# A new order for the input projection, and VectorE copies a third of the turned attention weights out of PSUM

## The chip, the cores and the metric

The kernel is one program on one core of a Trainium2 chip. The metric is device time in microseconds (us); each figure is that of one execution, or the median of several. Matrix products run on TensorE, elementwise work on VectorE (DVE in the profile), ScalarE (ACT) and GpSimd (POOL); SyncE (SP) issues most of the DMAs. Each engine works through its own list of instructions in order and waits on semaphores where the program says so.

## The reference

One step of a decoder layer, for a prompt of 1024 tokens and a sample group of 8 x 4 = 32 tokens; D = 1024, all in float32.

```python
sh1, sc1, g1, sh2, sc2, g2 = split(silu(c) @ w_ada + b_ada, 6)     # a 1024 x 6144 weight
h = rmsnorm(x, norm_mix) * (1 + sc1) + sh1
q, k, v, ca, cg = split(h @ w_in, 5)            # each 512 columns; w_in is 1024 x 2560
q, k = rmsnorm per head of 64 (q_norm, k_norm);  glu = ca * sigmoid(cg)
z = q @ k.T / 8 + bias;  keep = sigmoid(-z)     # 8 heads, strictly causal
a = sigmoid(z) * (product of keep over the keys between);  att = a @ v
cv = silu(layernorm(depthwise_conv(glu, width 31) + b))            # 512 channels, causal
x = x + g1 * (concat(att, cv) @ w_out)
x = x + g2 * moe(rmsnorm(x) * (1 + sc2) + sh2)  # 16 experts in 4 groups, top 2
```

Keys, values (before attention) and the last 30 rows of glu are outputs too. The sample tokens attend also to 1024 cached keys, read by a page table.

## The kernel before

**Start.** SP loads c, a row of biases, x tile 0 and then w_ada. The columns of w_ada for shift 1 and scale 1 come early, in two halves of the 1024 columns (`ada_early(hf, w)`, hf the half, w shift or scale). TensorE forms the rows of a half, turns them (`turn_rows(hf)`), and VectorE puts them into `modT`. ScalarE squares an x tile with a sum (`square_x`), VectorE forms the variance (`var_x`), GpSimd the power -1/2 (`rstd_x`), and ScalarE scales the tile into `hrow` (`norm_x`). TensorE turns the tile in eight blocks of 128x128 (`turn_h`), and ScalarE copies the blocks out of PSUM with the modulation applied, into `hT` (`evac_hT`, L975). Only tile 0 is turned before the first modulation half.

**Projection.** The 1024 tokens are 8 tiles of 128; the 32 sample tokens are a ninth. For each tile TensorE forms five chunks of 512 columns, in the order ca, cg, q, k, v (`CHUNKS = (3, 4, 0, 1, 2)`), each 8 products of a turned 128x128 block with 128x512 of w_in, two records each (L1441 for tile 0, L1461 for the others). Banks 0, 1, 3 and 4 take them; v shares bank 4 with cg. A product of 128x512 has the tokens on the output's partitions. So VectorE forms the gate row by row (L1977), TensorE turns its four blocks (`turn_post`, L1368) and ScalarE copies them into `glu_x` (L1000), which has channels on the partitions. For q and k ScalarE squares (L1050), VectorE sums and forms the variance (L1984, L1988), GpSimd takes the power (L800), VectorE scales (L2002), GpSimd multiplies by the norm weights (L808); TensorE turns them (`turn_post`, L1376), ScalarE copies, SP stores them turned. Between chunks TensorE takes one block of the rest of w_ada (`ada_late`, L1316). The sample's projection (`sample_chunks`, L1402) is last.

**Convolution.** 31 taps, each a multiply-add of VectorE over `glu_x` into `cvT`. In the projection the taps have 256 columns (two tiles) and two channel blocks alternate: `conv_part(t, part)` puts 16, 4 and 11 taps between the three steps of tile t's norms (L1954, L1957). The last 256 columns are left for attention: `conv_tap` (L2110, L2113), four channel blocks a tap, one or two taps at the end of each cycle, five taps behind the last. Five taps of another pair come in cycles 9 to 13.

**Attention.** 16 cycles. A cycle c is two units of 128 queries for a pair of heads, in three parts 3c, 3c+1 and 3c+2 of up to 512 keys; parts 3c+2 have 128, 256, 384 and 512 keys in turn, so four cycles make a group that repeats. For each part and each of the two heads: TensorE forms scores (L1495, L1501), ScalarE the two sigmoids (`keeps` L1090, `sigs` L1103), VectorE a running product (`scan`, L2062) and the weights (`weigh`, L2072), TensorE turns the weights in blocks of 128 (`turn_a`, L1523), ScalarE copies them out of PSUM into `aT` (`evac_aT`, L1113), TensorE forms the values (`values`, L1535). Part 3c-1 is turned at the beginning of cycle c. Between them lie pages of cached keys (L1545 turned, L1123 copied by ScalarE) and the sample's own attention (L1558, L1578). The two banks of turned blocks (4 and 5) are used in the order `ROUND`, and TensorE waits for the copy two places back (`turn_bank_free`).

**End of attention.** The LayerNorm over the first 512 columns (`ln_center` L2119, `ln_sum2` L2125, `ln_eps`, `ln_diag`, `ln_scale` L2182, `ln_swish` L2162 and L2165) is on VectorE among the last cycles and taps; the output product's first part (attention's channels, L1652) is TensorE's work beside it, and its second part (the convolution's) waits for `ln_done`. The mixture of experts follows, from 640 us on.

VectorE's order in a cycle before:

```python
for cy in range(CYCLES):
    scan(3 * cy);  (stick_s(b) in odd cycles);  weigh(3 * cy)
    scan(3 * cy + 1);  (evac_a_s or evac_o_s);  weigh(3 * cy + 1)
    scan(3 * cy + 2);  weigh(3 * cy + 2);  taps
```

Of the kernel before, what the change touches and what calls it, by code (L numbers as in the profile page):

```python
# [38 lines left out]
def decoder_step(nc, x_prompt, x_sample, cache_k, cache_v, state_conv, page_table, c_prompt, c_sample,  # L39
# [62 lines left out]
    with ctx:  # L102
# [79 lines left out]
        glu_t = mid[:, 3072:4096].rearrange("p (s n) -> p s n", s=2)  # L182
# [11 lines left out]
        G0 = NCH * GX  # L194
        glu_s = low[:, G0:G0 + NCH * DB * SX].rearrange("p (c b n) -> p c b n", c=NCH, b=DB)
# [59 lines left out]
        def small(*shape):  # L255
# [7 lines left out]
            if len(shape) == 3:  # L263
# [16 lines left out]
        r_maskb = sb("r_maskb", [P, (NT + 1) * E], BF16)[:, :]  # L280
# [34 lines left out]
                 "v_in dve_c pool_c").split()  # L315
# [19 lines left out]
        MM_ALL = NCHUNK * NTP + 1  # L335
        counted = {"hT_sb": 2 * NT, "mm_chunk": MM_ALL, "post_ps": 3 * NT}
# [6 lines left out]
        x_in = [sem(f"x_in{i}") for i in range(2)]  # L343
        kv_st = [sem(f"kv_st{i}") for i in range(2)]
# [16 lines left out]
        CHUNKS = (3, 4, 0, 1, 2)  # L361
        N_CONST = 16

        LN_AT = {1: 0, 2: 3}

        MODS_DONE = (3, 5, 7, NT)

        def late_chunk(t, n):

            q = NCHUNK * (t - 1) + n  # L370
            w, k = divmod(q, KD + 1)
            return w * KD + k if 1 <= t < NTP and k < KD else None
# [40 lines left out]
        def subs_before(u):  # L413

            return sum(k < u for k, _, _ in SUB)

# [18 lines left out]
        def _(sp):  # L435
# [30 lines left out]
            def load_w_in(k):  # L466
                sp.dma_start(w_in_sb[:, k, :], w_in[0, k * P:(k + 1) * P, :]).then_inc(w_in_in[k], 16)

            def load_first_x(t):
                sp.dma_start(xt[:, t % 2, :], xp[t * P:(t + 1) * P, :]).then_inc(x_in[t % 2], 16)  # L470
# [13 lines left out]
            load_first_x(1)  # L484
            for k in range(KD // 2, KD):
                load_w_in(k)
            sp.wait_ge(S["h_ready"], 1)
            load_first_x(2)
# [18 lines left out]

            sp.wait_ge(S["modT_ps"], 2)
            for n in range(NLBUF):
                load_late(n)  # L510


            def load_x(t):
                s = t % 2
# [3 lines left out]
                elif t == NTP:  # L518
                    sp.dma_start(xt[0:NS, s, :], xs).then_inc(x_in[s], 16)
# [2050 lines left out]
```

## Time and profile before

| | us |
|---|---|
| median of 3 runs | 1232.38 |
| lowest, highest | 1232.27, 1235.27 |
| span of the profiled execution | 1233.3 |
| TensorE busy in it | 1154.7 |
| VectorE, ScalarE, GpSimd busy | 600.7, 336.7, 254.3 |
| DMA | 253.37 MB |

The page gives the profiled execution's span and no time of its own beside it; the span lies between the lowest and the highest run. A span counts from the first to the last instruction. An engine's busy time is the union of its records, so overlapped instructions count once. A line of a timeline that ends in "x16" is sixteen records merged; what stands in brackets is the idle time before it and who ended it. A float32 product of 128x512 is two records.

### The profile page before, as it was taken

To read this page: it belongs to the slowest core of one execution; us is meant where nothing else is said; L and a number is where in the kernel's file an instruction comes from. 1 tells how busy PE (TensorE), PEld (TensorE's weight loads), DVE (VectorE), ACT (ScalarE), POOL (GpSimd) and SP (SyncE) were. 2 spreads that over 40 slices of the span, in tenths; PEclk is the share of its full clock that TensorE was granted. 3 is DMA by queue.
4 is the path that set the end of the run, shared out by engine and by line. 5 is a ranking of instruction groups with operands and counts; after the bars stand their busy time and mean duration, and the time that the engine had idled before them with its cause. 6 is when DMAs were issued, how large, how long until landed. Compare 5 with 4: busy or idle time off the path is not lost.

```text
span 1233.3 us, 19314 instructions
## 1 busy us (share of the span) xinstructions
PE 1154.7 (94%) x6769; PEld 540.8 (44%) x6769; DVE 600.7 (49%) x1161; ACT 336.7 (27%) x713; POOL 254.3 (21%) x312
## 2 busy tenths in 40 slices
PE   6999999999989899998999966999999999999996
PEld 4444444444446666665444433333333333333332
DVE  0010867786779999997965357111211211212212
ACT  2132221222138888887212221000000000000000
POOL 2011101221049600000100001123222222232322
PEclk9999999999999999999999986999999999999998
DMA  9843333322347465645833246996789878976663
GB/s 359 332 144 103 103 103 107 97 88 86 90 155 259 142 210 170 205 138 210 311 117 110 91 150 237 375 380 244 262 283 326 312 243 281 367 233 240 219 221 119
DMA packets 115859, 253.37 MB, mean 205 GB/s; under 512 B 15054, under 2 KB 29518, under 8 KB 114760
## 3 DMA queue, kind: packets, MB, share of 16 engines
q1 hardware_dynamic: 94241, 208.42, 48.6%
q0 software_dynamic: 17568, 39.35, 9.1%
q10 hardware_dynamic: 3984, 4.72, 1.1%
q8 instruction: 41, 0.67, 0.2%
q14 instruction: 25, 0.20, 0.0%
HBM read 399.77 MB, written 39.22 MB: 356 GB/s over the span
## 4 chain that ended last, share of the span: by engine, by line
PE 83%; DMA 5%; ACT 4%; issue 4%; DVE 3%; SPq 0%; ACTq 0%; POOL 0%; POOLq 0%; DVEq 0%
PE bank L1784 20%; PE bank L1461 20%; PE bank L1798 10%; PE bank L1652 8%; PE bank L1441 3%; PE bank L1495 2%; PE bank L1535 2%; PE bank L1545 2%; PE bank L1523 2%; PE bank L1774 2%; PE bank L1316 1%; DMA big<-in_w_up_dram 1%; DMA big<-in_w_down_dram 1%; PE bank L1558 1%; ACT mid L1123 1%
## 5 line engine op out<-in xcount | busy, mean ns | idle before, releaser
L1784 PE MATMUL bank<-big,mid 128*64 128x512 f32 x1232 | 283.1, 600 | 2.2 <-DMA big<-in_w_up_dram 1.7
L1461 PE MATMUL bank<-big 128*128 128x512 f32 x560 | 249.2, 598 | 0.1
L1461 PEld LDWEIGHTS bank<-big 128*128 128x128 f32 x560 | 103.7, 190 | 131.2 <-issue 131.2
L1784 PEld LDWEIGHTS bank<-big,mid 128*64 128x64 f32 x1232 | 87.1, 138 | 161.4 <-issue 160.5
L1957 DVE SCALAR_TENSOR_TENSOR cvT<-low,cw,cvT 128x256 f32<-128x256 f32 x360 | 156.9, 510 | 0.0
L1798 PE MATMUL bank<-big,mid 128*64 128x512 f32 x608 | 133.8, 592 | 1.2 <-DMA big<-in_w_down_dram 1.2
L2062 DVE TENSOR_TENSOR_SCAN big<-big 128x513 f32<-128x513 f32 (+4 forms) x96 | 90.2, 978 | 8.2 <-ACT big L1090 8.1
L2485 DVE TENSOR_TENSOR xt<-xt,bank 128x512 f32<-128x512 f32 x20 | 13.8, 688 | 148.5 <-ACT xt L1258 148.5
L2504 DVE TENSOR_TENSOR mid<-bank,low 128x512 f32<-128x512 f32 x38 | 24.5, 686 | 120.0 <-PE bank L1798 79.9
L1798 PEld LDWEIGHTS bank<-big,mid 128*64 128x64 f32 x608 | 44.0, 137 | 87.8 <-issue 87.8
L800 POOL TENSOR_TENSOR st<-st,mhalf 128x16 f32<-128x16 f32 (+1 forms) x9 | 25.2, 2801 | 252.6 <-DVE st L1988 243.9
L1253 ACT ACTIVATE mid<-bank 128x512 f32<-128x512 f32 x20 | 11.9, 597 | 209.2 <-PE bank L1774 209.2
L1652 PE MATMUL bank<-mid,cvT 128*128 128x512 f32 x128 | 56.6, 596 | 1.1 <-DVE cvT L2165 1.1
L899 POOL DMA_INDIRECT out_dram<-mid,o_col x19 | 19.1, 1004 | 184.8 <-DVE mid L2506 184.8
L1652 PE MATMUL bank<-mid,big 128*128 128x512 f32 x128 | 56.9, 596 | 0.0
L1090 ACT ACTIVATE big<-bank,nbb 128x512 f32<-128x512 f32 (+3 forms) x96 | 50.8, 585 | 17.0 <-PE bank L1501 12.1
L1523 PE MATMUL bank<-identf,big 128*128 128x128 f32 x288 | 45.8, 286 | 8.5 <-ACT big L1113 3.3
L2072 DVE TENSOR_TENSOR big<-big 128x512 f32<-128x512 f32 (+3 forms) x96 | 53.3, 592 | 0.4
L1103 ACT ACTIVATE big<-bank,bb 128x512 f32<-128x512 f32 (+3 forms) x96 | 51.2, 600 | 0.0
L2113 DVE SCALAR_TENSOR_TENSOR cvT<-low,cw,cvT 128x256 f32<-128x256 f32 x120 | 50.7, 487 | 0.0
L1270 ACT ACTIVATE mid<-bank 128x512 f32<-128x512 f32 x19 | 11.3, 597 | 139.7 <-PE bank L1791 139.7
L975 ACT ACTIVATE big<-bank,low 128x128 f32<-128x128 f32 x64 | 23.3, 465 | 91.4 <-PE bank L1355 56.8
(341 smaller groups left out, 1349.7 us busy)
## 6 DMA issues: line engine op xcount, KB each, us to landing
big<-in_w_gate_dram SPq DMA_DIRECT2D x42, 2048.0 KB
big<-in_w_up_dram SPq DMA_DIRECT2D x41, 2048.0 KB
big<-in_w_down_dram SPq DMA_DIRECT2D x41, 2048.0 KB
low<-in_w_ada_dram SPq DMA_DIRECT2D x32, 512.0 KB, 4.2
low<-in_cache_v_dram SPq DMA_DIRECT2D x64, 256.0 KB
big<-in_w_in_dram SPq DMA_DIRECT2D x8, 1280.0 KB, 17.1
xt<-in_x_prompt_dram SPq DMA_DIRECT2D x16, 512.0 KB, 4.7
mid<-in_w_ada_dram SPq DMA_DIRECT2D x8, 1024.0 KB, 13.9
```

The costliest lines, as they stand in the source:

```text
L1090: nc.scalar.activation(keep[w][h][:, first:first + n], bank[:, 2 * (i % 2) + h, 0:n], ACT.Sigmoid, scale=-(HD ** -0.5), bias=nbb[:, 2 * pa ...
L1103: nc.scalar.activation(sig[w][h][:, b0 * P:b1 * P], bank[:, 2 * (i % 2) + h, 0:n], ACT.Sigmoid, scale=HD ** -0.5, bias=bb[:, 2 * pair + h: ...
L1441: mm = pe.matmul(bank[:, cc, :], hT[:, 0, k, :], w_in_sb[:, k, cc * 512:(cc + 1) * 512], start=(k == 0), stop=(k == KD - 1))
L1461: mm = pe.matmul(bank[:, 4 if cc == 2 else cc, :], hT[:, s, k, :], w_in_sb[:, k, cc * 512:(cc + 1) * 512], start=(k == 0), stop=(k == KD - 1))
L1523: mm = pe.transpose(bank[:, TURN_BANK["a", 2 * i + h], (kb - b0) * P:(kb - b0 + 1) * P], sig[u % 2][h][:, kb * P:(kb + 1) * P], identf[:, :])
L1652: mm = pe.matmul(bank[:, 2 * (t % 2) + cc, :], cat[:, k % NPAIR, t * P:(t + 1) * P], w_out_sb[:, k, cc * 512:(cc + 1) * 512], start=(k == ...
L1784: mm = pe.matmul(bank[half, 2 * s + w, :], xgT[:, s, k, half], moving, start=(k == 0), stop=(k == KD - 1))
L1798: mm = pe.matmul(bank[half, 6 + w, :], actT[:, s, k, half], wd_sb[:, x, k, w * 512:(w + 1) * 512], start=(k == 0), stop=(k == KF - 1))
L1957: c.put(V.scalar_tensor_tensor(out, src, cw[:, ch, tap:tap + 1], out, ALU.mult, ALU.add))
L2062: V.tensor_tensor_scan(kept, kept, kept, 1.0, ALU.mult, ALU.bypass).then_inc(S["scan_done"], 1)
L2072: V.tensor_tensor(sig[w][h][:, b0 * P:b1 * P], sig[w][h][:, b0 * P:b1 * P], keep[w][h][:, first + b0 * P:first + b1 * P], ALU.mult).then_i ...
L2113: c.put(V.scalar_tensor_tensor(out, x, cw[:, ch, tap:tap + 1], out, ALU.mult, ALU.add))
```

## The change

- x tiles are normalised in place, and four are turned at the start (`GT = 4`); `hT` holds four tiles (512 tokens) side by side. ScalarE copies tiles 0 and 2 of the first group, VectorE 1 and 3. Tile t+3 is turned in tile t's turn later on.
- ca and cg are formed with the channels on the partitions: a 128x128 block of w_in is the stationary operand and 512 tokens move (`glu_piece`). VectorE forms the gate straight into `glu_x`, 512 columns at a time. The turns of the gate and ScalarE's copies are gone; the last 30 columns are turned back once for the output.
- Order on TensorE: gate of tokens 0 to 511; q, k, v of tiles 0 to 4; gate of tokens 512 to 1023; q, k, v of tiles 5 to 7; the sample. q and k alternate between banks 0, 1 and 2, 3; v has bank 4, the late w_ada blocks bank 7.
- w_in is loaded in two parts, the gate's columns first.
- All taps are in the projection and have 512 columns (`CONV`, `GLU_CONV`), the last 16 instructions around the sample's gate and norms. Attention and LayerNorm have no taps.
- In attention VectorE copies part 3c-1 (L1113 before), behind `weigh(3c)`, and part 47 behind the last `ln_sum2`. ScalarE copies the other two parts of a cycle.

```diff
-        hrow = big[:, A0:A0 + 2 * D].rearrange("p (s n) -> p s n", s=2)
-        hT = big[:, A0 + 2 * D:A0 + 4 * D].rearrange("p (s k n) -> p s k n", s=2, k=KD)
+        GT = 4
+        NGRP = NTP // GT
+        GW = GT * P
+        hT = big[:, A0:A0 + KD * GW].rearrange("p (k n) -> p k n", k=KD)
+        sq_x = sb("sq_x", [P, D])
...
+        GLU_BANK = (((3, 0), (4, 5), (2, 6), (3, 7)), ((2, 3), (0, 1), (2, 3), (0, 1)))
+        QK_BANK, V_BANK, LATE_BANK = (0, 2), 4, 7
...
@@ SP
-            load_first_x(0)
+            load_x(0)
+            load_x(1)
             load_early(0, 0, 0)
             load_early(0, 0, 1)
+            load_x(2)
+            load_x(3)
             load_early(0, 1, 0)
             load_early(0, 1, 1)
             for k in range(KD // 2):
-                load_w_in(k)
+                load_w_conv(k)
             for w in range(2):
                 for kh in range(2):
                     load_early(1, w, kh)
-            load_first_x(1)
             for k in range(KD // 2, KD):
-                load_w_in(k)
+                load_w_conv(k)
...
+            for i in range(KD // 2):
+                load_w_qkv(i)
...
+                if t == GT + 1:
+                    for p in range(piece(GT, 2) + 1, piece(GT + 1, 0)):
+                        next_late(p)
...
@@ ScalarE
+            for t in (0, 2):
+                square_x(t)
+                square_x(t + 1)
+                norm_x(t)
+                norm_x(t + 1)
+            for hf in range(2):
+                evac_hT(0, hf)
+                evac_hT(2, hf)
+            for c in range(NCH):
+                gate_glu(0, c)
...
                 if c >= 1:
-                    evac_aT(3 * c - 1)
                     evac_o(2 * c - 2)
...
@@ TensorE
+            for t in range(GT):
+                turn_h(t, 0)
+            ada_early(0, 0)
+            ada_early(0, 1)
+            turn_rows(0)
+            pe.wait_ge(S["hT_sb"], 2)
+            pe.wait_ge(S["hT_dve"], 2)
+            for w in range(2):
+                glu_piece(0, 0, w, 0, KD // 2)
+            turn_h(0, 1)
+            turn_h(1, 1)
+            for w in range(2):
+                glu_piece(0, 1, w, 0, KD // 2)
+            ada_early(1, 0)
+            ada_early(1, 1)
+            glu_piece(0, 2, 0, 0, 2)
+            turn_rows(1)
+            glu_piece(0, 2, 0, 2, KD // 2)
+            turn_h(2, 1)
+            turn_h(3, 1)
...
+            def qkv(t):
...
+                qkv_piece(t, 0)
+                if t >= 1:
+                    turn_post(t - 1)
+                qkv_piece(t, 1)
+                if GT <= t + 3 < NT:
+                    for hf in range(2):
+                        turn_h(t + 3, hf)
+                if t == NTP - 2:
+                    turn_conv_row()
...
+                qkv_piece(t, 2)
...
             def values(u):
...
-                pe.wait_ge(S["at_sb"], 2 * subs_before(u + 1))
+                n = subs_before(u + 1)
+                pe.wait_ge(S["at_sb"], 2 * (n - n // 3))
+                if n >= 3:
+                    pe.wait_ge(S["at_dve"], 2 * (n // 3))
...
@@ VectorE
+            def conv_taps(g, chs, t0, t1):
+                n0 = g * GW
...
+                for tap in range(t0, t1):
+                    for ch in chs:
+                        out = cvT[:, ch, n0:n0 + GW]
+                        src = glu_x[:, ch, n0 + tap:n0 + tap + GW]
...
+            ODD, EVEN = (2, 3), (0, 1)
+            CONV = {(0, 0): [(0, EVEN, 0, 6)], (0, 1): [(0, EVEN, 6, 11)],
+                    (1, 0): [(0, EVEN, 11, 18)], (1, 1): [(0, EVEN, 18, 23)],
+                    (2, 0): [(0, EVEN, 23, 30)], (2, 1): [(0, EVEN, 30, CW), (0, ODD, 0, 4)],
+                    (3, 0): [(0, ODD, 4, 11)], (3, 1): [(0, ODD, 11, 16)],
+                    (4, 0): [(0, ODD, 16, 23)], (4, 1): [(0, ODD, 23, CW)],
+                    (5, 0): [(1, EVEN, 12, 20)], (5, 1): [(1, EVEN, 20, 26)],
+                    (6, 0): [(1, EVEN, 26, CW), (1, ODD, 0, 3)], (6, 1): [(1, ODD, 3, 9)],
+                    (7, 0): [(1, ODD, 9, 17)], (7, 1): [(1, ODD, 17, 23)]}
+            GLU_CONV = {2: (0, 6), 3: (6, 12)}
...
+                if t == GT + 1:
+                    late_rows(3)
+                    for ch in range(NCH):
+                        if ch in GLU_CONV:
+                            conv_taps(1, EVEN, *GLU_CONV[ch])
+                        glu(1, ch)
                 conv_part(t, 0)
...
+                conv_part(t, 1)
+            conv_taps(1, ODD, 23, 27)
...
             late_rows(NADA - 1)
+            conv_taps(1, ODD, 27, CW)
...
+            def evac_aT(i):
+                u, b0, b1 = SUB[i]
+                if u >= 2:
+                    dve.wait_ge(S["pv_mm"], u - 1)
+                for h in range(2):
+                    dve.wait_ge(S["at_ps"], 2 * i + h + 1)
+                    V.tensor_copy(aT[u % 2][h][:, b0 * P:b1 * P], bank[:, TURN_BANK["a", 2 * i + h], 0:(b1 - b0) * P])\
+                        .then_inc(S["at_dve"], 1)
...
                 weigh(3 * cy)
+                if cy >= 1:
+                    evac_aT(3 * cy - 1)
                 scan(3 * cy + 1)
...
-                if LATE_FROM <= cy < LATE_FROM + CW - LATE_TAP:
-                    tap = LATE_TAP + cy - LATE_FROM
-                    conv_taps(NTP // 2 - 2, (2, 3), tap, tap + 1)
-                for tap in range(TAPS_BY[cy], TAPS_BY[cy + 1]):
-                    conv_tap(tap)
...
+            evac_aT(3 * CYCLES - 1)
             evac_o_s(DB - 1)
```

In the diff above `@@` lines name the engine. Between `conv_taps(1, ODD, 23, 27)` and `late_rows(NADA - 1)` stand the sample's gate, sum and variance, and behind `conv_taps(1, ODD, 27, CW)` the memsets, the sample's scaling (L2032, `qk_scaled`) and the copies for `q_bd` (L2045).

## Rows read from the trace of the kernel before

**Rows 1.** Busy time by stage: stage, its us, then each engine's busy us (records), clock, DMA.
```profile
67.56:348.95 281.39, 281.39 (x972) 126.33 (x976) 174.65 (x389) 59.99 (x124) 46.62 (x23) 1.00 0.31 94
387.68:577.11 189.43, 171.19 (x1970) 116.52 (x1968) 172.00 (x324) 156.44 (x361) 33.07 (x36) 0.99 0.52 174
577.11:610.30 33.19, 29.53 (x225) 16.62 (x225) 31.64 (x53) 13.89 (x26) 1.01 (x1) 1.00 0.87 321
```

**Rows 2.** The same view, two groups of four attention cycles (PE, PEld, DVE, ACT, POOL).
```profile
387.68:442.86 55.18, 50.20 (x582) 34.34 (x580) 52.22 (x87) 46.38 (x108) 33.07 (x36) 1.00 0.59 204
442.86:498.03 55.17, 50.20 (x582) 34.32 (x580) 51.34 (x101) 46.37 (x107) 0.00 (x0) 1.00 0.55 181
```

**Rows 3.** The same two stretches, VectorE's taps of L2113 alone.
```profile
387.68:442.86 55.18, 9.97 (x20) 1.00 0.59 204
442.86:498.03 55.17, 12.97 (x32) 1.00 0.55 181
```

**Rows 4.** Waits of TensorE in attention, 387 to 575: us in total, times, longest.
```profile
PE bank L1545 <- ACT big L1113: 11.7, 14, 1.2
```

**Rows 5.** Busy time by stage, 4 to 8 us; the last number is GB/s.
```profile
4.00:8.00 4.00, 1.99 (x24) 1.50 (x24) 1.21 (x1) 0.30 (x2) 3.56 (x18) 1.00 1.00 387
```

**Rows 6.** Timeline of ScalarE at the start: start, us, what.
```profile
8.36 1.06 ACT L958 ACTIVATE big<-xt 128x1024 f32<-128x1024 f32 x1
10.46 1.15 ACT L964 ACTIVATE big<-xt,st 128x1024 f32<-128x1024 f32 x1 [0.95 <-POOL st L792]
21.49 1.50 ACT L975 ACTIVATE big<-bank,low 128x128 f32<-128x128 f32 x4 [9.88 <-DVE low L1936]
```

**Rows 7.** Timeline of TensorE at the start.
```profile
15.66 0.65 PE L1305 MATMUL bank<-low,ones_row 1*32 1x128 f32 x8
16.24 3.64 PE L1336 MATMUL bank<-mid,cT 128*32 128x128 f32 x64
23.09 7.09 PE L1441 MATMUL bank<-big 128*128 128x512 f32 x12 [2.16 <-ACT big L975]
```

**Rows 8.** Timeline of TensorE, two tiles of the projection (205 to 246).
```profile
220.96 7.13 PE L1461 MATMUL bank<-big 128*128 128x512 f32 x16
...
243.19 0.60 PE L1368 MATMUL bank<-identf,mid 128*128 128x128 f32 x4
```

**Rows 9.** Timeline of VectorE and GpSimd, the same stretch.
```profile
206.70 11.96 DVE L1957 SCALAR_TENSOR_TENSOR cvT<-low,cw,cvT 128x256 f32<-128x256 f32 x30
...
226.23 1.23 DVE L2002 TENSOR_TENSOR mid<-bank,st 128x1024 f32<-128x1024 f32 x1
227.38 10.89 DVE L1957 SCALAR_TENSOR_TENSOR cvT<-low,cw,cvT 128x256 f32<-128x256 f32 x22
...
244.02 0.69 DVE L1977 TENSOR_TENSOR mid<-bank,mid 128x512 f32<-128x512 f32 x1 [5.76 <-ACT mid L1039]
...
227.54 2.53 POOL L808 TENSOR_TENSOR mid<-mid,qkw 128x1024 f32<-128x1024 f32 x1 [0.82 <-DVE mid L2002]
```

**Rows 10.** Timeline from tile 7's key product (its end at 340.67) to attention.
```profile
340.67 0.16 PEld L1316 LDWEIGHTS bank<-low,cT 128*32 128x32 f32 x8 [0.76 <-issue]
...
347.42 10.11 DVE L1957 SCALAR_TENSOR_TENSOR cvT<-low,cw,cvT 128x256 f32<-128x256 f32 x20
...
359.96 0.42 DVE L2032 TENSOR_TENSOR mid<-bank,st 128x256 f32<-128x256 f32 x1 [0.50 <-POOL st L800]
...
360.54 1.13 PE L1495 MATMUL bank<-big 64*128 64x512 f32 x4 [1.26 <-ACT big L1012]
```

**Rows 11.** Timeline of ScalarE in attention, behind a copy of L1113.
```profile
454.16 1.05 ACT L1090 ACTIVATE big<-bank,nbb 128x384 f32<-128x384 f32 x2 [0.49 <-PE bank L1501]
```

**Rows 12.** Timeline of VectorE and TensorE at the end of attention.
```profile
589.44 3.73 DVE L2125 TENSOR_REDUCE big<-big 128x512 f32<-128x2048 f32 x1
...
592.96 1.98 PE L1652 MATMUL bank<-mid,big 128*128 128x512 f32 x4
...
610.30 14.00 PE L1652 MATMUL bank<-mid,cvT 128*128 128x512 f32 x32 [1.11 <-DVE cvT L2165]
```

More of the change, by code:

```diff
@@ L194, in decoder_step @@
         G0 = NCH * GX
+        x_row = [xt[:, t, :] for t in range(2)] + [glu_x[:, NCH - 2 + t, TAIL:TAIL + D] for t in range(2)]
+        x_row += [xt[:, t % 2, :] for t in range(GT, NT)]
         glu_s = low[:, G0:G0 + NCH * DB * SX].rearrange("p (c b n) -> p c b n", c=NCH, b=DB)
@@ L343, in decoder_step @@
         x_in = [sem(f"x_in{i}") for i in range(2)]
+        x_mid = [sem(f"x_mid{i}") for i in range(2)]
+        qkv_in = [sem(f"qkv_in{i}") for i in range(KD // 2)]
         kv_st = [sem(f"kv_st{i}") for i in range(2)]
@@ L1425, in turn_state, with glu_piece @@
                 mm.then_inc(S["st_ps"], 1)
-            turn_h(0)
+            def glu_piece(g, c, w, k0=0, k1=KD):
+                out_bank, col = GLU_BANK[g][c][w], 3 * AW + w * CC + c * P
+                for k in range(k0, k1):
+                    if g == 0:
+                        pe.wait_ge(w_in_in[k], 16)
+                    mm = pe.matmul(bank[:, out_bank, :], w_in_sb[:, k, col:col + P], hT[:, k, :],
+                                   start=(k == 0), stop=(k == KD - 1))
+                if k1 == KD:
+                    mm.then_inc(S["mm_chunk"], 1)
@@ new lines, in qkv_piece @@
+            def qkv_piece(t, j):
+                n0 = t % GT * P
+                for k in range(KD):
+                    if t == 0:
+                        pe.wait_ge(qkv_in[k // 2], 16)
+                    mm = pe.matmul(bank[:, V_BANK if j == 2 else QK_BANK[t % 2] + j, :], hT[:, k, n0:n0 + P],
+                                   w_in_sb[:, k, j * 512:(j + 1) * 512], start=(k == 0), stop=(k == KD - 1))
+                mm.then_inc(S["mm_chunk"], 1)
+                for n in late_chunks(piece(t, j)):
+                    ada_late(n)
@@ L1428, in _ @@
+            for t in range(GT):
+                turn_h(t, 0)
+            ada_early(0, 0)
             ada_early(0, 1)
             turn_rows(0)
[L1430 to L1446 removed]
@@ L1474, in _ @@
+            for t in range(GT + 1, NTP):
+                qkv(t)
             sample_chunks()
             turn_post(NTP - 1)
-            turn_post(NTP)
+            turn_sample_glu()
             pe.wait_ge(S["qk_var"], NT)
@@ L2102, in evac_o_s @@
                         .then_inc(S["s_o"], 1)
-            def conv_tap(tap):
-                n0 = SEQ - 2 * P
-                for ch in range(NCH):
-                    out, x = cvT[:, ch, n0:SEQ], glu_x[:, ch, n0 + tap:SEQ + tap]
-                    if tap == 0:
-                        c.put(V.tensor_scalar(out, x, cw[:, ch, 0:1], cw[:, ch, CW:CW + 1], ALU.mult, ALU.add))
-                    else:
-                        c.wait(back=NCH - 1)
-                        c.put(V.scalar_tensor_tensor(out, x, cw[:, ch, tap:tap + 1], out, ALU.mult, ALU.add))
             def ln_center(j, in_bank):
```

512 lines of the change are left out of this document (265 added, 247 removed).

## The prediction

> **What bounds the kernel now.** I read the table of stages first, then the chain of waits, then engine by engine the seams between stages. The change touches the first 610 of 1233 us. From 67.56 to 348.95 TensorE is busy 281.39 of 281.39 us [rows 1]: this is the projection, it is TensorE's, and VectorE's 174.65 us there are hidden. The reader should see that this cover is thin: VectorE is in order, so what counts is what it has queued before a result that TensorE waits for, not its share.
>
> In attention (387.68 to 577.11) every engine looks full: TensorE 171.19, VectorE 172.00, ScalarE 156.44 of 189.43 us [rows 1]. Which of them sets the pace is told by two neighbouring groups of four cycles: they last 55.18 and 55.17 us [rows 2], though VectorE does 20 convolution taps in one and 32 in the other [rows 3]. Twelve taps more (3.0 us more busy there), no time more. So VectorE is full because it was given filler. TensorE has 5.0 us idle in each group; its longest wait on ScalarE is for L1113 (11.7 us in 14 places) [rows 4].
>
> **The change part by part.**
>
> *The start (before the first product).* Before, one x tile is normalised and turned before TensorE takes the first-half modulation; after, four are, and TensorE's queue has turn_h(0..3, 0) ahead of ada_early(0, 0). Three more x tiles of 0.52 MB come early, two of them behind half of the first 4 MB of w_ada; at 0.39 MB/us [rows 5] tile 2 lands near 14.5 and tile 3 near 15.8 us. ScalarE needs 1.2 us for a square with its read-out and 1.15 for a norm [rows 6]: squares of 2 and 3 end at 16.9, norms at 19.2. A half turn, 1.0 us, gives 20.2. Then the two passes of ada_early, 0.65 + 3.64 = 4.29 us each at the slow pace seen [rows 7], give 28.8; before, the second pass began at 15.66 and ended at 19.9. From there to the first product took 3.2 us, and now ScalarE turns out two blocks of four (1.50 us more) [rows 6]: 33.5 instead of 23.09. **+10.4.** If TensorE were at its fast pace, the two passes would take 3.8 less: between +6.6 and +10.4; I take the row's own pace. The later loads (w_in in two parts, 1 MB of x instead of 0.5) are hidden: everything for the second half is landed some 10 us before TensorE gets there.
>
> *The projection itself.* 320 products of 128x512 before and after. Sixteen records of them take 7.06 us, that is 8 products [rows 8]. What goes are the turns of gated rows: 0.44 us for four [rows 8], seven groups before the point I measure at, -3.1; half of the first x turns are now ahead of the first product, -0.9; the turn of the last 30 columns +0.4; one w_ada block more ahead of that point +0.6; the wait for the second half of the modulation is 0.9 shorter. Sum -3.9. The point is T7, the end of tile 7's key product: 340.67 before [rows 10], 347.2 after. **+6.5 with the start.** ScalarE's eight copies into glu_x go too; they were behind TensorE and give nothing. The waits for banks (queries and keys now alternate, values have bank 4) are met: turn_post(t) needs VectorE's and GpSimd's work 9.8 us after the key product and TensorE gets there after 15.8. SP's queue now passes eight load_late before store_kv(4); what waits on that store is two tiles away. I cost these at nothing.
>
> *The seam to attention.* A tap of 256 columns follows the last in 0.40 us (30 in 11.96) [rows 9]; 512 columns out of PSUM cost VectorE 0.69 and 1024 cost 1.23 [rows 9], so 256 more are 0.27 and a wide tap costs 0.67. Next to GpSimd's 2.53 us multiplication 22 taps took 10.89, 2.1 more than 22 x 0.40 [rows 9]; that comes once a tile. All taps are now in the projection: 248 wide ones, 166 us, where some 360 narrow ones, 145 us, were. Up to tile 4 this fits: 24 taps are 16.1 + 2.1, the norm chain with its wait for GpSimd 5.9, together 24.1, and TensorE's tile is 24.6. Tiles 5 to 7 have 28 taps: 18.8 + 2.1 + 5.9 = 26.8 against about 24.7. VectorE meets tile 5 on time and tile 7 some 3.4 us late. From T7 the query/key scaling ends before at +6.8, after at +10.3; then 12 taps with GpSimd beside them, 10.1, and 8 more, 5.3: +25.7. Only then come the sample's gate, sum and variance (0.9), late_rows (0.4), 8 more taps (5.3), memsets and the sample's scaling (0.7): +33.1, and scores(0) waits for that scaling. Before, 20 narrow taps (10.11 us from 347.42) ended just as the sample's product did, the scaling came at 359.96 and scores(0) at 360.54, T7 + 19.9 [rows 10]. **+13.3.** TensorE is done with the sample at T7 + 16.3, so nothing covers it. Queued behind the late scaling on VectorE are the eight copies of q_bd and scan(0), so all of attention moves. Bounds: VectorE on time at tile 7, +9.8; taps that do not overlap at all (0.075 more each, 84 of them from tile 5 on), +19.6.
>
> The Trainium skill (VectorE: DVE Perf Modes, section on the TRN2 errata) says that a fixed cost is paid per instruction and that tiles of 512 or more amortise it. That speaks for the wide taps, and the rows agree: two narrow taps 0.80, one wide 0.67. By its 58 + N cycles a wide tap would be 0.59 us and the seam an estimated +11. The Trainium skill (SBUF: State Buffer, section Who interferes with whom) lets a two-input VectorE instruction and a GpSimd read exclude each other; the 2.1 us beside the 2.53 us multiplication agree.
>
> *Attention.* ScalarE loses 32 copies (0.46 to 1.10 us a pair, 3.2 us in four cycles), VectorE gets them (0.55 to 1.3 a pair, 3.7) and loses 13 us of taps in four cycles. For VectorE rows 2 and 3 say nothing is gained. For ScalarE I looked at what follows the moved copy: L1090, which waits 0.49 us for TensorE right after [rows 11]; of the four places in a group three have such a wait (0.49, 0.49, 0.71) and the fourth is met within 0.1. The long waits on L1113 are for another copy, that of the first part. The new copy stands in VectorE's queue ahead of scan(3c+1) and waits for turn_a(3c-1): it makes that scan about 0.7 to 1.2 us later, and the room of the taps (3.25 us a cycle) takes it. **0.** Bounds: all of ScalarE's relief, four groups of 3.2, -12.8; all of VectorE's copies on the path, +14.6. Nearest is 0, the row with the wait.
>
> *The last cycle.* Here VectorE is on the path (577.11 on). Copy 44 stands ahead of scan(46): +1.0. Copy 47 comes after ln_sum2, 3.73 us that began at 589.44 [rows 12]; values(31) now waits for it. ln_sum2 ends at 594.1, the copy (1.3) at 595.4, values(31) at 596.5; before it ended at 592.96 [rows 12]. The output product's first part then has 32 records, 14.1 us, with 2 us of LayerNorm between, so the second part can begin at 612.6; VectorE's own line (statistics, scale 606.1, sigmoids 609.1, swish 4.3), relieved of 12 taps but later, gives 613.4, before 610.30 [rows 12]. **+3.1.** Bounds: -3.1 (taps gone from the line, no copy in it) to +3.1. Later work is the same.
>
> Sum: 6.5 + 13.3 + 0 + 3.1 = 22.9. The profiled span is 1233.3, the median 1232.4 and the range of the runs holds it, so I add to the median: **1255.3 us**.
>
> **Rivals.** (a) *Attention was VectorE's after all.* For it: VectorE's 52.22 of 55.18 us [rows 2]. Then TensorE becomes the bound, and at most its idle time from 360.5 to 610 goes, 25.8 us (3.9 + 18.2 + 3.7), with the last cycle in it: 1232.4 + 19.8 - 25.8 = 1226.4, faster. It decides from a group of four cycles at 51.6 us, with the 7.6 us outside the groups gone too (12.2 us of the 19.8 over 3.4 groups). Against it: twelve taps more for nothing. The Trainium skill (Perfetto Trace Analysis, section Optimizing Scalar/DVE Operations) advises the opposite move, from VectorE to ScalarE, where VectorE is saturated; by that rule the copies would cost up to the +14.6 above were the taps not gone. (b) *ScalarE's relief counts in full*: -12.8, 1242.5. (c) *The seam is hidden*, because VectorE keeps up and scores(0) stays at T7 + 20: 1242.0. Against it: 28 wide taps stand between tile 7's scaling and the sample's. (d) *Wide taps do not overlap*: the seam is +19.6, 1261.6, and a wait more at tiles 6 and 7 up to 1266.
>
> **Numbers.** Forecast as it stands (1249 to 1261): 0.62. (a) 0.09, partly paid: half of it decides for faster or the same; (b) 0.09; (c) 0.10; (d) 0.10. The range 1240 to 1264 takes in (b), (c) and most of (d). About 0.3% (3.7 us) is what a measurement of this kernel can tell from no change. Faster 0.05, same 0.04, slower 0.91.
>
> **What would show it.** First 128x512 product near 33 us, not 23. T7 near 347. VectorE without idle time from tile 6 on, and TensorE idle some 15 us between the sample product and scores(0). Groups of four cycles at 55.2 us, with VectorE's busy time down to about 43. Second part of the output product 3 us later after attention's start than before. Wrong would be: a group below 54 us, or a gap at the seam under 10 us.

## The result, and the profile after

| | before | after |
|---|---|---|
| median, us | 1232.49 | 1262.26 |
| lowest to highest | 1232.27 to 1235.27 | 1257.96 to 1263.36 |
| span of the profiled execution | 1233.3 | 1261.6 (timed 1263.36) |

The ratio of the times, after to before, is 1.0227, with a 95% interval of 1.0205 to 1.025. A later set of five runs of the changed kernel gave 1259.44 against 1233.82 (1.0201, 1.0179 to 1.0222). The kernel is slower by 25 to 30 us; the forecast was +22.9. The first median lies 1.3 us above the narrow band of the forecast (1249 to 1261), the later one lies in it, and both lie in its range.

I follow the loss by moments that all kernels have. T7 is the end of tile 7's key product. "Mean" is the product of the LayerNorm's mean in cycle 14. "First" and "second" are the beginnings of the output product's two parts. The seam is the stretch from T7 to scores(0). The rows of before are [rows 10, 12], its mean product began at 575.95. The second profile of the changed kernel is from the later set.

| us | T7 | T7 to scores(0) | to mean | to first | to second | to the end |
|---|---|---|---|---|---|---|
| before | 340.67 | 19.87 | 215.41 | 17.01 | 17.34 | 623.0 |
| after | 346.52 | 32.72 | 216.27 | 20.41 | 19.55 | 626.1 |
| after, second profile | 343.96 | 32.73 | 217.30 | 20.39 | 17.85 | 625.5 |

TensorE at the start of the changed kernel (start, us, what, idle time and who ended it), to be read against [rows 7]:

```profile
18.20 2.15 PE L1420 MATMUL bank<-identf,low 128*128 128x128 f32 x8 [4.07 <-ACT low L1019]
...
20.87 3.64 PE L1402 MATMUL bank<-mid,cT 128*32 128x128 f32 x64
24.44 0.65 PE L1368 MATMUL bank<-low,ones_row 1*32 1x128 f32 x8
25.02 2.27 PE L1402 MATMUL bank<-mid,cT 128*32 128x128 f32 x64
...
31.86 8.83 PE L1502 MATMUL bank<-big 128*128 128x512 f32 x16 [3.51 <-ACT big L1031]
...
59.81 8.80 PE L1502 MATMUL bank<-big 128*128 128x512 f32 x16 [1.51 <-ACT big L1031]
```

The two passes of ada_early stand behind the turns of four tiles, as forecast, but only the first is slow (3.64 us); the second takes 2.27. The first product comes 8.8 us later than before, not 10.4. The last row is the other half of the channels: 16 records in 8.80 us, where the second profile has 7.11 at the same place. I call this a clock fall: TensorE's granted clock goes from 2.4 to 1.2 GHz for some microseconds behind a wait.

VectorE and then TensorE at the seam, same columns, against [rows 10]:

```profile
351.05 1.22 DVE L2141 TENSOR_REDUCE st<-mid 128x16 f32<-128x1024 f32 x1
...
355.48 1.22 DVE L2156 TENSOR_TENSOR mid<-bank,st 128x1024 f32<-128x1024 f32 x1 [3.01 <-POOL st L856]
356.62 15.46 DVE L2101 SCALAR_TENSOR_TENSOR cvT<-low,cw,cvT 128x512 f32<-128x512 f32 x20
372.01 0.28 DVE L2166 TENSOR_TENSOR mid<-bank,mid 128x128 f32<-128x128 f32 x1
...
373.10 5.38 DVE L2101 SCALAR_TENSOR_TENSOR cvT<-low,cw,cvT 128x512 f32<-128x512 f32 x8
...
378.76 0.42 DVE L2184 TENSOR_TENSOR mid<-bank,st 128x256 f32<-128x256 f32 x1
```

```profile
362.90 1.09 PE L1438 MATMUL bank<-identf,mid 128*128 128x128 f32 x8
372.34 0.48 PE L1452 MATMUL bank<-identf,mid 128*128 128x128 f32 x1 [8.34 <-DVE mid L2166]
379.24 2.08 PE L1618 MATMUL bank<-big 64*128 64x512 f32 x4 [6.43 <-DVE mid L2184]
```

This is the largest loss. The reduction of tile 7 begins 4.5 us after T7, 3.4 us behind the end of ScalarE's square (347.64), with no idle time ahead of it: VectorE is late. Then it has 20 taps (0.77 each, GpSimd beside them) and 8 more between it and the scaling L2184 that scores(0) waits for. TensorE, done with the sample at 364, is idle for 14.8 us in two waits.

Busy time in two neighbouring groups of four cycles (us, then PE, PEld, DVE, ACT, POOL, clock, DMA share, GB/s), against [rows 2]:

```profile
407.48:462.66 55.18, 50.21 (x582) 34.33 (x580) 47.75 (x77) 44.01 (x100) 28.89 (x36) 1.00 0.51 173
462.66:517.83 55.17, 50.19 (x581) 34.36 (x581) 40.63 (x75) 43.99 (x99) 0.00 (x0) 1.00 0.56 185
```

VectorE is relieved of 4.5 and 10.7 us, ScalarE of 2.4, and the group lasts what it lasted. (GpSimd is busy 28.89 us in the first group and not at all in the second.) TensorE's waits from 407 to 595 are the same too, to be read against [rows 4] (L1178 is L1113 before):

```profile
PE bank L1671 <- ACT big L1178: 11.7, 14, 1.2
```

The last cycle, VectorE, TensorE and GpSimd, against [rows 12]:

```profile
609.93 3.67 DVE L2277 TENSOR_REDUCE big<-big 128x512 f32<-128x2048 f32 x1
...
613.53 1.27 DVE L2235 COPY big<-bank 128x512 f32<-128x512 f32 x2
...
614.90 1.09 PE L1661 MATMUL bank<-big 128*64 128x128 f32 x16 [2.60 <-DVE big L2235]
615.92 3.51 PE L1778 MATMUL bank<-mid,big 128*128 128x512 f32 x4
...
621.65 1.27 POOL L886 TENSOR_TENSOR big<-cvT 128x512 f32<-128x512 f32 x1
621.71 2.88 DVE L2322 TENSOR_SCALAR big<-identf,st 128x128 f32<-128x128 f32 x4 [1.13 <-POOL st L896]
...
635.47 14.00 PE L1778 MATMUL bank<-mid,cvT 128*128 128x512 f32 x32 [1.11 <-DVE cvT L2312]
```

Copy 47 (613.53) follows ln_sum2 at once, and values(31) waits 2.60 us for it. Two things here were not forecast: four records take 3.51 us instead of 1.98, and VectorE's four small ln_diag instructions take 2.88 us beside GpSimd's last sum, which before waited for the taps.

### The profile page after: what moved, and what is told of

Its sections match the earlier page's. It is cut to its first block, busy times and chain, and to the rows that moved or that the text cites. A ratio compares the mean times of both kernels' runs of the same rounds, so it can differ in the third digit from the quotient of the medians.

```text
span 1261.6 us, 18989 instructions
## 1 busy us (share of the span) xinstructions
PE 1156.1 (92%) x6741; PEld 538.2 (43%) x6741; DVE 589.9 (47%) x961; ACT 318.7 (25%) x658; POOL 251.5 (20%) x312
## 4 chain that ended last, share of the span: by engine, by line
PE 76%; DVE 8%; DMA 5%; ACT 5%; issue 4%; POOL 1%; SPq 0%; ACTq 0%; POOLq 0%; DVEq 0%
PE bank L1910 20%; PE bank L1512 9%; PE bank L1924 9%; PE bank L1502 9%; PE bank L1778 8%; DVE cvT L2101 5%; PE bank L1618 2%; PE bank L1661 2%; DMA big<-in_w_gate_dram 2%; PE bank L1671 2%; PE bank L1646 2%; PE bank L1900 2%; PE bank L1684 1%; DMA big<-in_w_up_dram 1%; ACT mid L1188 1%
## 5 line engine op out<-in xcount | busy, mean ns | idle before, releaser
L2101 DVE SCALAR_TENSOR_TENSOR cvT<-low,cw,cvT 128x512 f32<-128x512 f32 x240 | 177.0, 810 | 0.0
L1512 PE MATMUL bank<-big 128*128 128x512 f32 x384 | 169.8, 595 | 0.0
L1502 PE MATMUL bank<-big 128*128 128x512 f32 x256 | 116.8, 611 | 5.0 <-ACT big L1031 5.0
L1512 PEld LDWEIGHTS bank<-big 128*128 128x128 f32 x384 | 71.1, 190 | 85.0 <-issue 85.0
L1502 PEld LDWEIGHTS bank<-big 128*128 128x128 f32 x256 | 48.6, 195 | 64.9 <-issue 59.4
L1316 ACT ACTIVATE mid<-bank 128x512 f32<-128x512 f32 x20 | 11.9, 597 | 207.5 <-PE bank L1900 196.7
L1618 PE MATMUL bank<-big 64*128 64x512 f32 (+3 forms) x192 | 46.8, 566 | 7.4 <-DVE mid L2184 6.4
```

The source lines that it names most:

```text
L1502: mm = pe.matmul(bank[:, out_bank, :], w_in_sb[:, k, col:col + P], hT[:, k, :], start=(k == 0), stop=(k == KD - 1))
L1512: mm = pe.matmul(bank[:, V_BANK if j == 2 else QK_BANK[t % 2] + j, :], hT[:, k, n0:n0 + P], w_in_sb[:, k, j * 512:(j + 1) * 512], start=(k ...
L1618: mm = pe.matmul(bank[:, 2 * (i % 2) + h, 0:n], stage[64 * h:64 * h + 64, s, 0, qb * P:(qb + 1) * P], stage[64 * h:64 * h + 64, s, 1, b0 * ...
L2101: c.put(V.scalar_tensor_tensor(out, src, cw[:, ch, tap:tap + 1], out, ALU.mult, ALU.add))
```

## The experiments

Each kernel was timed in five or more rounds beside the kernel before; the ratios are to the kernel before on the same chip.

### The changed kernel again

> The changed kernel itself, on the same chip as the next three, as their measure. Theory: the two clock falls seen in its first profile (16 records of the gate in 8.80 us at 59.8 where other runs need 7.11, and 4 records of the output product in 3.51 where 1.98 is full speed) make its time vary from run to run; profiles without them are 2 to 3 us shorter, 1256 to 1262.

1259.44 us, ratio 1.0201. Its profile has 7.11 us at 58.95 and 1.98 us at 614.38, so neither clock fall, and a span of 1257.7 against 1261.6. In the first profile the fall at 59 put T7 2.6 us later (346.52 against 343.96, of which 0.9 is a later first product), and the one at 616 made "to second" 1.7 longer. At these two places the clock falls in some executions and not in others.

### The late taps out of the seam

```diff
-            conv_taps(1, ODD, 23, 27)
-            conv_taps(1, ODD, 27, CW)
+                if 23 + cy < CW:                       # at the end of cycle cy
+                    conv_taps(1, ODD, 23 + cy, 24 + cy)
...
```

The edit also makes GpSimd's last sum wait for these taps, which end in cycle 7, long before that sum.

> The changed kernel with the last 16 wide taps (channels 2 and 3, taps 23 to 30 of the second half) taken out of the seam and done in attention, one tap pair at the end of each of the cycles 0 to 7; GpSimd's last sum waits for them. Theory (the seam is VectorE's queue of taps): the 16 taps are 16 x 0.67 to 0.77 = 11 to 12 us between tile 7's scaling and the sample's; scores(0) begins near T7 + 21.5 instead of T7 + 32.7, groups of four cycles stay at 55.2 us, and the time is 11 us below the changed kernel's, 1251. Rival 1 (attention is VectorE's): 8 cycles get 1.4 us each and give all of it back, groups near 60.5 us, 1262. Rival 2 (the seam waits for something else, the sample's norms on GpSimd or the stored keys): scores(0) moves by under 4 us, 1258 or more.

1248.84 us, ratio 1.0131 (1.0107 to 1.0155), 8.6 us less than the changed kernel by the ratios (the two were timed in different sets, each beside the kernel before). From T7 to scores(0) it took 22.61 us instead of 32.73. VectorE and TensorE at the seam:

```profile
354.39 10.15 DVE L2102 SCALAR_TENSOR_TENSOR cvT<-low,cw,cvT 128x512 f32<-128x512 f32 x12
364.47 0.28 DVE L2166 TENSOR_TENSOR mid<-bank,mid 128x128 f32<-128x128 f32 x1
...
366.88 2.08 PE L1619 MATMUL bank<-big 64*128 64x512 f32 x4 [1.75 <-DVE mid L2183]
```

And a group of cycles with three of the eight tap pairs in it, 4.20 us of taps (VectorE 45.30 us busy, not 40.63):

```profile
449.26:504.37 55.11, 50.12 (x583) 34.31 (x581) 45.30 (x84) 43.96 (x99) 0.00 (x0) 1.00 0.55 185
```

The group ahead of it, with four pairs, lasted 54.70 us. The seam is VectorE's queue of taps, and the cycles take taps for nothing. Rival 1 and rival 2 are out.

### The copies undone, and the copies alone

In the first kernel ScalarE copies all parts again. In the second the kernel before gets the copies and keeps its taps.

```diff
 in the changed kernel (the semaphore counts that go with it are left out):
-                if cy >= 1:
-                    evac_aT(3 * cy - 1)                # VectorE
...
-            evac_aT(3 * CYCLES - 1)
...
+                    evac_aT(3 * c - 1)                 # ScalarE, behind sigmoids(3c+1)
...
+            evac_aT(3 * CYCLES - 1)
 in the kernel before: the reverse
```

> The changed kernel with only attention's copies undone: ScalarE copies all three parts again, VectorE none. Theory (the move is worth 0 in the cycles and costs at the end): groups stay at 55.2 us with VectorE down to 37 and ScalarE up to 46.4 us; from the beginning of attention to the second part of the output product 3 to 5.6 us less than in the changed kernel, time 1257 to 1259. Rival 1 (ScalarE's relief counts in full): groups of 58.4 us, 1272 or more. Rival 2 (VectorE's copies are on the path in the cycles too): groups of 51.6 us, 1248 or less.

> The kernel before with attention's copies alone: VectorE copies part 3c-1, with the convolution's narrow taps still in the cycles. Theory (neither engine's busy time sets the pace, but there is no room left on VectorE): VectorE's 52.2 and 51.3 us in a group become 55.9 and 55.0 of 55.2, so the groups grow by 0.5 to 2 us each, and the last cycle by 1 to 3 us: 1236 to 1243. Rival 1 (room is still there, all of the change's attention cost is at the end): groups 55.2, 1233.5 to 1236. Rival 2 (ScalarE's relief counts): groups of 52 us, 1222.

Undone: 1253.12 us, ratio 1.0162 (1.0139 to 1.0186), 4.8 us less than the changed kernel by the ratios. The time is 4 us under the 1257 to 1259 expected; the stretch named there, attention's beginning to the second part, came as expected, 252.3 us against 255.5 and 256.2 in the two profiles of the changed kernel. Alone: 1241.51 us, ratio 1.006 (1.0039 to 1.0081), 7.4 us more than before. A group of each:

```profile
458.87:514.04 55.17, 50.21 (x582) 34.34 (x582) 37.67 (x67) 46.37 (x106) 0.00 (x0) 1.00 0.52 182
```

```profile
442.15:497.33 55.18, 50.18 (x584) 34.32 (x580) 53.90 (x108) 43.99 (x98) 0.00 (x0) 1.00 0.59 193
```

With VectorE at 37.7 and at 53.9 us of 55.2, and ScalarE at 46.4 and 44.0, the group is the same to 0.01 us. My expectation for the copies alone named a time that held and a mechanism that did not: the groups did not grow (rival 1 had them right and the time wrong). From scores(0) to the mean it took 214.8 us (before 215.4). Nearly all of the loss is behind it: from the mean to the second part 41.4 us against 34.35. With the copies undone this stretch is 34.86.

The stretch grew by 7.0 us with the taps, and by 3.9 (no clock fall) or 5.6 us (with one) without them. The reason is in the profile of the copies alone, which has the fall too (3.63 us for four records): one tap more, four instructions of 1.65 us, stands between ln_sum2 and copy 47, so values(31) waits 4.18 us and not 2.60.

```profile
590.35 3.67 DVE L2143 TENSOR_REDUCE big<-big 128x512 f32<-128x2048 f32 x1
...
593.95 1.65 DVE L2131 SCALAR_TENSOR_TENSOR cvT<-low,cw,cvT 128x256 f32<-128x256 f32 x4
595.53 1.27 DVE L2090 COPY big<-bank 128x512 f32<-128x512 f32 x2
...
596.90 1.97 PE L1544 MATMUL bank<-big 128*64 128x128 f32 x16 [4.18 <-DVE big L2090]
...
598.80 3.63 PE L1661 MATMUL bank<-mid,big 128*128 128x512 f32 x4
```

### Copy 47 alone given back, and GpSimd's sum held back

```diff
-            return i % 3 == 2                          # parts that VectorE copies
+            return i % 3 == 2 and i < 3 * CYCLES - 1
```

> The changed kernel with one pair of copies given back: ScalarE copies part 47, the last, VectorE the other fifteen. Theory (the copy waits for ln_sum2, 3.67 us on VectorE, and values(31) for the copy, and while TensorE waits its clock falls): from the mean's product to the second part of the output product 36 us instead of 40.0, so 4 us less than the changed kernel; what is left over the 34.9 us with all copies on ScalarE is copy 44, ahead of a scan, 1 us. Rival (the cost is spread over all copies that stand ahead of scans): 39 us, 1 us less.

1254.01 us, ratio 1.0157. From the mean to the second part 35.78 us, which is the 36 expected; the changed kernel's second profile has 38.24, its first 39.96. Over the 34.86 with all copies undone 0.9 us is left; that this is copy 44, ahead of a scan, is argued.

In the second kernel all copies are as in the changed kernel.

```diff
+            pool.wait_ge(S["conv_done"], N0["conv_done"] + 2)
             pool.wait_ge(S["pv_mm"], U)
             ln_sum(1)
 and VectorE, behind ln_swish(0):
+            dve.sem_inc(S["conv_done"], 1)
```

> The changed kernel with GpSimd's last sum over the channels held back until the first swish is done, as in the kernel before (there the taps held it back). Theory (the sum, now free at 621.65, lies beside VectorE's four ln_diag instructions and makes them 2.88 us instead of 0.9): ln_diag is 2 us shorter, but TensorE's own line is busy with the output product's first part until 1.1 us before the second part begins, so only the 0.7 us wait for ln_diag goes: 0.7 to 1.5 us less. Rival (VectorE's line alone sets the second part): 2.0 us less. Rival 2 (the sum is now late for the second LayerNorm): 1 us more or no change.

1257.26 us, ratio 1.0187 (1.0165 to 1.021), not separated from the changed kernel's by timing. The profile is plain:

```profile
618.86 0.88 DVE L2323 TENSOR_SCALAR big<-identf,st 128x128 f32<-128x128 f32 x4 [1.13 <-POOL st L896]
```

0.88 us instead of 2.88, and 37.28 us from the mean to the second part instead of 38.24: 1.0 less, within what the theory gave. The Trainium skill (SBUF: State Buffer, section Who interferes with whom) counts tensor_scalar among the operations that can take the port pair shared with GpSimd, where its operands allow it, and then one of the two is blocked; these two rows agree. Which port these instructions took no run shows.

### The start

First kernel: turns of tiles 2 and 3 behind the two passes (the edit shown). Second kernel: also x tiles 2 and 3 loaded behind both passes' weights, and turned behind turn_rows(0).

```diff
-            for t in range(GT):
-                turn_h(t, 0)
+            turn_h(0, 0)
+            turn_h(1, 0)
             ada_early(0, 0)
             ada_early(0, 1)
+            turn_h(2, 0)
+            turn_h(3, 0)
```

> The changed kernel with TensorE's order at the start altered: only tiles 0 and 1 are turned ahead of the two passes of the modulation's first half, tiles 2 and 3 behind them. Theory (the passes wait in TensorE's queue behind the turns, and those behind ScalarE's norms at 19.2): the passes begin near 13 and 18 instead of 20.9 and 25.0, the second ends near 22.5, and the first 128x512 product begins near 27.5 instead of 31.9; nothing later gives it back, since the projection is TensorE's: 4 us less, 1258. Rival 1 (the weights w_ada come late because x tiles 2 and 3 are ahead of them): the second pass cannot begin before 22, first product at 31, under 1 us less. Rival 2 (given back at the wait for the second half of the modulation, whose weights come by DMA): first product at 27.5, but the second half begins at 59.8 as before, time unchanged.

> The changed kernel with the start altered in both places: x tiles 2 and 3 are loaded behind all of w_ada's first half, and turned behind turn_rows(0). Theory (with the turns behind the passes, the second pass waited 2.87 us for its weights, because 1 MB of x was ahead of them): both passes end near 20, the norms of tiles 2 and 3 near 22, first 128x512 product near 25 us instead of 27.8 (only the turns moved) and 31 (changed kernel): 5.5 to 6 us less than the changed kernel, 1253.5. Rival (ScalarE is then the last: its four squares and norms end no earlier because x tile 3 lands at 18.5): first product at 27.5, no more than the turns alone gave.

TensorE with the turns alone moved:

```profile
14.52 3.24 PE L1402 MATMUL bank<-mid,cT 128*32 128x128 f32 x64
...
21.99 1.08 PE L1402 MATMUL bank<-mid,cT 128*32 128x128 f32 x32 [2.87 <-DMA mid<-in_w_ada_dram]
...
27.82 8.63 PE L1502 MATMUL bank<-big 128*128 128x512 f32 x16 [3.51 <-ACT big L1031]
```

The first product begins at 27.8 and T7 is 340.58 instead of 343.96: 3.4 us, near the 4 us of the theory, and the queue of turns was the cause of these. The other 4.7 us of the later first product (27.8 against 23.09) stay: TensorE now waits 2.87 us for w_ada, and 3.51 us for ScalarE's copies where before it waited 2.16. The timed median does not show it: 1256.79 us, ratio 1.0201, the same as the changed kernel's, with single runs from 1251.8 to 1261.5. So 3.4 us is shown in one profile and not in the median.

With the loads moved too, the first product is at 28.2 and nothing more is won (1257.94 us, ratio 1.0184): the rival. T7 is 343.41, so in this profile even the 2.8 us of the first product were nearly all given back: its 16 records took 9.39 us and the 16 behind the 1.51 us wait 8.78, where the second profile of the changed kernel has 8.83 and 7.11. ScalarE waits for the tiles:

```profile
19.33 1.06 ACT L1013 ACTIVATE sq_x<-low 128x1024 f32<-128x1024 f32 x1 [6.44 <-DMA low<-in_x_prompt_dram]
...
22.14 1.06 ACT L1013 ACTIVATE sq_x<-low 128x1024 f32<-128x1024 f32 x1 [1.66 <-DMA low<-in_x_prompt_dram]
```

I had tile 3 landing at 18.5; ScalarE could begin tile 2 at 19.3 and tile 3 at 22.1. Something has to be late: 2 MB of x and 4 MB of w_ada are both wanted before the first product, and the DMAs moved 394 GB/s on average from 4 to 24 us.

### What paces attention

Not the busy time of VectorE or ScalarE. TensorE waits 11.7 us in 14 places for L1178, ScalarE's copy of turned weights. So in each cycle I put the copy of part 3c ahead of the copy of a unit's output (`evac_o`), which ScalarE did first, in the changed kernel and in the one before.

```diff
+                evac_aT(3 * c)
                 if c >= 1:
                     evac_o(2 * c - 1)
-                evac_aT(3 * c)
```

> The changed kernel with two neighbouring steps of ScalarE exchanged in each cycle: the copy of part 3c comes ahead of the copy of unit 2c-1's output (0.31 us) instead of behind it. Theory (attention's pace is the hand-over of a turned bank: TensorE waits 0.76 to 1.22 us for ScalarE's copy of part 3c in every cycle, and no engine's busy time sets it): the wait is 0.15 to 0.3 us shorter in each of 16 cycles, a group of four cycles 54.0 to 54.6 us instead of 55.17, time 2.5 to 4.5 us less. Rival (TensorE's 50.2 us and its other waits set the pace, the wait returns at another place): groups stay at 55.17 us.

> The kernel before with ScalarE's two steps exchanged in each cycle: the copy of part 3c ahead of the copy of unit 2c-1's output. Theory (attention's pace is the hand-over of the turned bank in both kernels): groups of four cycles at 54.6 us instead of 55.17, as in the changed kernel; 3 to 5 us less than before, 1229 to 1231. Rival (before, VectorE with its taps, 52 of 55 us busy, is the next bound): groups fall by less than 0.2 us, 1233.

A group in the changed kernel, then one in the kernel before, with this edit:

```profile
484.15:538.75 54.60, 50.13 (x582) 34.31 (x580) 40.58 (x75) 43.93 (x98) 0.00 (x0) 1.00 0.56 185
```

```profile
467.65:522.32 54.67, 50.20 (x582) 34.31 (x580) 51.74 (x103) 46.37 (x106) 0.00 (x0) 1.00 0.55 184
```

In the changed kernel: 1253.22 us, ratio 1.0155 (1.0132 to 1.0178), a group of 54.60 us, and 212.6 us from scores(0) to the mean instead of 217.3. It is the only edit that shortened the groups throughout. Of these 4.7 us some 3.2 are two clock falls of 1.6 each in the profile compared with (granted clock 0.71 at 432 to 437 and 0.66 at 546 to 551, where this one has 1.00). The first 56 us of attention are no shorter. That leaves 1.5 us, which is 0.57 in each of the 2.7 groups behind them. In the kernel before: 1232.29 us, ratio 0.9987 (0.9972 to 1.0001), so no difference that the timing can tell, and less than the 3 to 5 us expected. Its profile has 213.1 us instead of 215.4, and its group is 54.67 us with VectorE busy 51.74 of them: the taps did not hold it back, so the rival is out, and VectorE at 52 of 55 us was not even the next bound. The waits for L1113 fell there from 11.7 to 9.8 us.

### All of it together

The changed kernel with both edits of the start, the last 14 tap pairs in attention (one a cycle), ScalarE's copies, the late sum and the exchange; and the same with VectorE's copies in cycles 1 to 14.

> The changed kernel's projection order with what the experiments point to: start altered in both places; the last 14 tap pairs of the second half in attention, one a cycle; ScalarE copies all turned parts again; GpSimd's last sum behind the first swish; ScalarE's two steps exchanged. Theory, against before: end of tile 7's key product 3 us earlier (start +2, projection -4.6), scores(0) at T7 + 19.3 (-0.5), attention -4.7, last cycle and LayerNorm -0.5: 1224 to 1227, faster than both kernels. Rival 1 (taps in the cycles and the exchange collide on VectorE): attention gives nothing, 1230. Rival 2 (the tap queue is only moved, tile 7's lateness still shows at the seam): 1228 to 1230.

> The same as the one before, but VectorE copies part 3c-1 in cycles 1 to 14; ScalarE copies the parts 44 and 47. Theory (inside the cycles the moved copies are worth nothing either way, whichever way the pace is set): within 1.5 us of the one before. Rival (with the hand-over faster, ScalarE's relief of 0.6 us a cycle begins to count): 4 to 9 us less than the one before. Rival 2 (VectorE, with taps and copies, becomes the bound): 3 us more.

1238.03 us (ratio 1.003, 1.0015 to 1.0045) and 1237.12 us (1.002, 1.0001 to 1.0038): 21 us better than the changed kernel by the ratios, still not better than the kernel before, and 11 to 14 us above the 1224 to 1227 expected. The two differ by 0.9 us, so VectorE's copies inside the cycles are worth nothing here either. From the mean to the second part both need 33.9 us, 0.5 less than before. The miss is at the seam, at the start and, in the profile of the first, in attention:

```profile
361.06 0.27 PE L1455 MATMUL bank<-identf,mid 128*128 128x128 f32 x1
365.06 2.08 PE L1623 MATMUL bank<-big 64*128 64x512 f32 x4 [3.73 <-DMA big<-out_dram]
```

With no tap in the way scores(0) begins at T7 + 21.3, not 19.3: now it waits for what is staged by DMA, which the taps had covered. T7 is 343.7 where I had 338: the first product came at 28.05 and not near 25, its 16 records took 9.87 us where the changed kernel's took 8.83, and 16 records behind the 1.51 us wait at 57 took 8.80 us. The first of the two kernels also shows the clock at 0.72 and 0.86 from 392 to 408 and needs 218.4 us to the mean, the second 212.4 with the clock at 1.00 there; I had 210.7 for both.

## Why the prediction was right

The mechanism was right in every large term: the seam alone was to be +13.3 of +22.9 and was 12.9. That the sum comes as near as it does is in part luck, since errors cancel: the start was put 1.6 to 2.5 us too high, the last cycle and what follows it 3.3 to 5.6 too low.

- **Start, forecast +10.4 (bound +6.6): measured +8.8 and +7.9.** Right mechanism: TensorE's queue had the passes behind four turns, and moving two of them gave 3.2 us of first product back. The term was too large because I gave both passes the slow pace of [rows 7]; the second took 2.27 and, in the second profile, 1.95.
- **The projection itself, -3.9: measured -4.6** (first product to T7 312.96 in the second profile, 317.58 before), -2.9 in the first profile with its 1.7 us clock fall. (My 0.44 us for four turned blocks is the step from start to start, 243.19 to 243.63; the row in [rows 8] prints 0.60, which overlaps what follows.) T7 with the start: +6.5 forecast, +5.9 and +3.3 measured.
- **The seam, +13.3: measured +12.85 in both profiles**, VectorE 3.4 us late at tile 7 as forecast, TensorE idle 14.8 us (forecast some 15), scores(0) at T7 + 32.7 (forecast 33.1). The experiment that took 16 taps away gave 10.1 of it back. A wide tap took 0.67 us alone and 0.77 in the stretch with GpSimd's multiplication.
- **Attention, 0: measured 0.00 us a group**, from both sides: copies undone, copies alone, and the two last kernels, which differ in the copies by 0.9 us of time. Why it is 0 was right for ScalarE (the moved copy is not the one that TensorE waits for), though it was relieved of 2.4 us a group and not of 3.2. But I bounded VectorE's part by a room of 3.25 us a cycle from its taps; with the taps there too, at 53.9 of 55.2 us, the group was still 55.18. The argument from twelve taps more [rows 2, 3] was weaker than I made it: in the group with more taps VectorE was busy 51.34 us, in the other 52.22, so the two could not tell what more work on VectorE does. The experiments can.
- **Last cycle, +3.1: measured +3.9 without and +5.6 with a clock fall.** values(31) came 3.4 us later, as forecast (614.90, where before's 591.93 shifted by 19.56 is 611.49); copy 44 cost some 0.9 (forecast 1.0). What is mis-sized is what follows: GpSimd's sum beside ln_diag (1.0 us) and TensorE's clock behind the wait for the copy (1.5) were not in it. My upper bound of +3.1 was no bound.
- **Sum, +22.9: measured +24.4 between the spans of before and the second profile** (3.3 + 12.9 + 1.9 + 3.9 + 2.5), +28.3 in the first. The two terms that I set to zero, attention's first cycles and everything after the second part, hold the rest: 0.9 to 1.9 and 2.5 to 3.1 us. Nine other kernels of the new order, with the same work after the second part, needed 621.9 to 624.0 us for it, the kernel before with ScalarE's steps exchanged 619.4. So this stretch varies by more than the 2.5 to 3.1 us without any edit to it. But both profiles of the changed kernel lie at the top (625.5 and 626.1), and why stays open.

Of the rivals, (a), (b) and (c) are ruled out by the groups and by the seam. (d) is not met either: it had 0.075 us more for each wide tap, and they took 0.67 us.

## What to carry to other kernels

An engine at 52 of 55 us need not be the bound. Give it some microseconds less and some more and see whether the period moves; here it was shorter only when the one copy that TensorE waits for came earlier. Work that is free in the middle of a loop is not free at its end, where the same engine's long reductions stand in line; give the last one or two turns of a loop an order of their own. Filler in an in-order queue belongs where nobody waits, not ahead of the hand-over between stages, and when it is taken out, look for the wait that it covered.

## What the hardware showed unexpectedly

A short wait of TensorE can be followed by a stretch at half its clock, and then costs more than itself. Behind the same wait of 1.51 us at 57 to 60, the same 16 records took 7.10 to 7.11 us in six profiles of kernels with the new order and 8.72 to 8.80 in the other five. Behind the wait for copy 47 the same four records took 1.98 us in two profiles and 2.7 to 3.7 in six; in the four kernels of the new order that have no such wait they took 1.98 each time. In attention a stretch of two cycles at 541 to 571 lasted 29.60 us in the second profile of the changed kernel, whose granted clock was 0.90 and 0.85 there:

```profile
541.29:548.00 6.71, 5.14 (x38) 3.02 (x36) 5.21 (x9) 4.98 (x11) 0.00 (x0) 0.90 0.00 0
548.00:555.00 7.00, 7.00 (x102) 4.92 (x102) 4.11 (x5) 5.03 (x10) 0.00 (x0) 0.85 0.32 91
```

and 28.03 us in the kernel with the turns moved, at clock 1.00. Each of these three falls from 2.4 to 1.2 GHz cost 1.5 to 1.7 us (8.80 against 7.11, 3.51 against 1.98, 29.60 against 28.03), and it is not the same ones that fall in each execution. That more waits of 1 to 4 us make more falls is argued, not shown, since only one execution of each kernel has a profile. For the same reason, gains of 1 to 3 us seen in one profile here (the start, the late sum, the exchange in the kernel before) are shown in their place and not in the medians.
